# Convolution norm and output products moved into the attention loop; mixer tables ahead of the output products

## The edit

The convolution's chain is moved into the iterations: product with the gate at i = 12, sum of squares and root at i = 13, spread and scale at i = 14 and 15 (one PSUM bank, 3, in place of two), the high and low parts at i = 15 and 16, and the out1 products k = 4 to 7 of m = 0, 1, 2 at i = 16, 17, 18 ahead of the values' products. Turns of steps 10 to 15 are written as plain products with the identity. An added Sqrt of one element stands at the end of ScalarE's loop. In the mixer `mixer_tables_pe(i)` is put ahead of `mixer_back_pe(i - 2)`.

```diff
+    BARE = 10
     def pe_turn(g):
-                    e.transpose(ps[:, 5 + hh, j * P:(j + 1) * P], real_at(g, hh, j), ident[:, :])
+                    turned = ps[:, 5 + hh, j * P:(j + 1) * P]
+                    if g < BARE:
+                        e.transpose(turned, real_at(g, hh, j), ident[:, :])
+                    else:
+                        e.matmul(turned, real_at(g, hh, j), ident[:, :], start=True, stop=True)
     def pe_conv_spread(m):
-            ge(e, c1_y, m - 1)
-            e.matmul(ps[:, (4, 3)[m % 2], :], spread1[:, m * P:(m + 1) * P], ...)
+            ge(e, c1_y, m)
+            e.matmul(ps[:, 3, :], spread1[:, m * P:(m + 1) * P], ...)
     def act_conv_hi(m):
+            if m == 0:
+                e.wait_ge(n1_ok, 32)
 # the loop, TensorE
+                if i == 13:
+                    for m in range(4):
+                        pe_conv_sum(m)
                 if 2 <= i < 18:
                     pe_turn(i - 2)
+                if i in (14, 15):
+                    pe_conv_spread(2 * (i - 14))
                 if i < 12:
                     wide_pe(e, Unit(12 + i))
+                if i >= 16:
+                    out1_pe(e, i - 16, (4, 5, 6, 7), last=False)
                 if i >= 3:
                     pe_pv(i - 3)
-                if i == 14:
-                    for m in range(4):
-                        pe_conv_sum(m)
+                if i in (14, 15):
+                    pe_conv_spread(2 * (i - 14) + 1)
 # the loop, VectorE
                 if 2 <= i < 18:
                     dve_turn(i - 2)
-                if i == 17:
-                    dve_conv_inverse()
+                if i == 12:
+                    conv_dve(e, 3)
+                if i in (14, 15):
+                    dve_conv_scale(2 * (i - 14))
+                if i == 16:
+                    dve_conv_lo(2)
+                    dve_conv_lo(3)
...
                 if i >= 3:
                     dve_sums(i - 3)
-                if 4 <= i < 12 and i % 2:
+                if i in (14, 15):
+                    dve_conv_scale(2 * (i - 14) + 1)
+                if i == 13:
+                    dve_conv_inverse()
+                if i == 15:
+                    dve_conv_lo(0)
+                    dve_conv_lo(1)
+                if i in (5, 7, 9):
                     conv_dve(e, (i - 4) // 2)
 # the loop, ScalarE
+                if i == 13:
+                    act_conv_root()
                 if i < 16:
                     act_exp(i)
-                if i == 15:
-                    act_conv_root()
...
-                if i in (12, 13):
-                    act_conv_square(2 * (i - 12))
-                    act_conv_square(2 * (i - 12) + 1)
+                if i == 12:
+                    for m in range(4):
+                        act_conv_square(m)
+                if i in (15, 16):
+                    act_conv_hi(2 * (i - 15))
+                    act_conv_hi(2 * (i - 15) + 1)
+                if i == 17:
+                    act.did(e.activation(small[:, 3, 6:7], eps5[:, :], ACT.Sqrt))
 # behind the loop, TensorE
-            for m in range(4):
-                pe_conv_spread(m)
-            for m in range(3):
-                out1_pe(e, m, (4, 5, 6, 7), last=False)
+            out1_pe(e, 3, (4, 5, 6, 7), last=False)
             for p in range(4):
                 pe_out(p)
-            out1_pe(e, 3, (4, 5, 6, 7), last=False)
             for m in range(4):
                 out1_pe(e, m, (0, 1, 2, 3), first=False)
 # (act_conv_hi, dve_conv_scale and dve_conv_lo behind the loop are gone)
 # the mixer, TensorE
             if 1 <= i <= KT:
                 mixer_states_pe(e, i - 1)
+            if i < KT:
+                mixer_tables_pe(e, i)
             if i >= 2:
                 mixer_back_pe(e, i - 2)
-            if i < KT:
-                mixer_tables_pe(e, i)
```

More of the change, by code:

```diff
@@ L847, in pe_conv_spread @@
                 e.wait_ge(c1_inv, 1)
-            ge(e, c1_y, m - 1)
-            e.matmul(ps[:, (4, 3)[m % 2], :], spread1[:, m * P:(m + 1) * P], rt[0:16, 0:SEQ], start=True, stop=True)\
+            ge(e, c1_y, m)
+            e.matmul(ps[:, 3, :], spread1[:, m * P:(m + 1) * P], rt[0:16, 0:SEQ], start=True, stop=True)\
                 .then_inc(c1_b, 1)
@@ L917, in dve_conv_scale @@
             y = qkvb[:, 12 + m, REAL]
-            e.scalar_tensor_tensor(y, y, vec("out_norm", 4 + m), ps[:, (4, 3)[m % 2], :], ALU.mult,
+            e.scalar_tensor_tensor(y, y, vec("out_norm", 4 + m), ps[:, 3, :], ALU.mult,
                                    ALU.mult).then_inc(c1_y, 1)
@@ L1042, in attention1 @@
         elif who == "act":
-            act_conv_hi(0)
-            act_conv_hi(1)
             act_roots()
-            act_conv_hi(2)
-            act_conv_hi(3)
             for p in range(4):
@@ L1050, in attention1 @@
         else:
-            dve_conv_scale(0)
-            dve_conv_scale(1)
-            dve_conv_lo(0)
             dve_roots_sum()
[L1055 to L1059, removed]
             dve_roots()
```

## The computation

```python
# first block: x is [512, 1024] with 16 meta tokens ahead of it, 8 heads of 64
y_attn = forgetting_attention(q, k, v, log_f)              # 16 head pairs x query tiles on the chip
y_conv = b_gate * causal_depthwise_conv(c_gate * u, conv_w)
y = concatenate([head_rms_norm(y_attn, 8, out_norm_g[:512]),
                 head_rms_norm(y_conv, 8, out_norm_g[512:])])
h = h + y @ w_out                                          # "out1" in the kernel
...
# second block, state-space mixer, in chunks of 128 tokens
bu = einsum("tbgc,gpc->tbgp", u_chunk, bb)                 # input matrices
x = associative_scan(a, bu) + powers * x0
y = real(einsum("tbgp,gcp->tbgc", x, c)) + d_skip * u      # output matrices
g = gelu(y); val, gate = split(g @ w_glu); x = x + val * sigmoid(gate)
```

## The kernel as it stood

| | before |
|---|---|
| time, median of 3 runs | 2143.59 us (2141.41 to 2146.18) |
| the profiled execution | 2140.28 us, span 2138.1 us |
| mean granted TensorE clock | 0.970 |
| busy: TensorE / VectorE / ScalarE / GpSimd | 2039.1 / 1229.7 / 814.6 / 463.9 us |
| chain that ended last: TensorE / VectorE | 87% / 9% |
| its largest lines: L440 (unit products) / L612 (wide products) | 69% / 7% |
| end of the loop: values (L833) / out1 (L762) / spread (L849) | see the rows |

### Its profile

The page is one execution under the profiler, slowest core; times in us unless marked ns, Lnnn a source line. Parts: engine busy times, 40 slices in busy tenths (PEclk is TensorE's granted clock), DMA queues, the critical chain, the costliest instruction groups (busy, mean ns, idle before and its releaser), DMA issues.

```text
span 2138.1 us, 26620 instructions
## 1 busy us (share of the span) xinstructions
PE 2039.1 (95%) x9680; PEld 1621.2 (76%) x9680; DVE 1229.7 (58%) x1695; ACT 814.6 (38%) x1245; POOL 463.9 (22%) x626
## 2 busy tenths in 40 slices
PE   8999999999999879999999989999888999999988
PEld 8998688888887767877878877655664877877877
DVE  5445355556355994577375557533485577365555
ACT  4323232122135884344243235322364444243333
POOL 3200039998815451100000011011100100000010
PEclk9999699999999999999999999999897999999999
DMA  4221023264442322222223233212100222223222
GB/s 151 90 73 61 20 89 102 90 214 155 165 164 82 140 100 89 89 87 90 99 89 109 79 108 99 76 62 68 50 26 21 79 88 95 92 99 109 79 98 99
DMA packets 54866, 201.69 MB, mean 94 GB/s; under 512 B 6438, under 2 KB 6950, under 8 KB 53740
## 3 DMA queue, kind: packets, MB, share of 16 engines
q1 hardware_dynamic: 47132, 166.39, 23.3%
q0 software_dynamic: 7632, 33.91, 4.4%
HBM read 184.51 MB, written 15.77 MB: 94 GB/s over the span
## 4 chain that ended last, share of the span: by engine, by line
PE 87%; DVE 9%; ACT 1%; issue 1%; DMA 1%; POOLq 0%; POOL 0%; SPq 0%; DVEq 0%; ACTq 0%
PE ps L440 69%; PE ps L612 7%; PE ps L762 2%; PE ps L572 1%; PE ps L833 1%; PE ps L554 1%; DVE t L1779 1%; PE ps L1755 1%; DMA cp<-mix_cp 1%; PE ps L793 0%; PE ps L819 0%; DVE rstd L535 0%; DVE t L564 0%; PE ps L1746 0%; DVE pp L1595 0%
## 5 line engine op out<-in xcount | busy, mean ns | idle before, releaser
L440 PE MATMUL ps<-x_hi,w_hi 128*128 128x512 f32 x1280 | 512.3, 400 | 2.7 <-DVE w_lo L426 2.6
L440 PE MATMUL ps<-x_lo,w_hi 128*128 128x512 f32 x1280 | 507.6, 397 | 0.0
L440 PE MATMUL ps<-x_hi,w_lo 128*128 128x512 f32 x1280 | 505.4, 395 | 0.0
L426 DVE TENSOR_TENSOR w_lo<-raw,w_hi 128x1024 fp32r<-128x1024 f32 x308 | 401.1, 1305 | 175.2 <-ACT w_hi L422 174.8
L422 ACT ACTIVATE w_hi<-raw 128x1024 fp32r<-128x1024 f32 x308 | 321.7, 1048 | 215.5 <-DMA raw<-in_wstream 131.9
L440 PE MATMUL ps<-a_hi,w_hi 128*128 128x512 f32 x864 | 345.0, 399 | 10.8 <-DVE pp L1595 4.8
L440 PE MATMUL ps<-a_lo,w_hi 128*128 128x512 f32 x864 | 342.5, 396 | 0.0
L440 PE MATMUL ps<-a_hi,w_lo 128*128 128x512 f32 x864 | 342.4, 396 | 0.0
L440 PEld LDWEIGHTS ps<-x_hi,w_hi 128*128 128x128 f32 x1280 | 241.6, 189 | 84.0 <-issue 23.1
L440 PEld LDWEIGHTS ps<-x_hi,w_lo 128*128 128x128 f32 x1280 | 241.7, 189 | 55.5
L440 PEld LDWEIGHTS ps<-x_lo,w_hi 128*128 128x128 f32 x1280 | 241.4, 189 | 55.2 <-issue 1.2
(11 more groups left out here) (360 smaller groups left out, 2540.4 us busy)
## 6 DMA issues: line engine op xcount, KB each, us to landing
raw<-in_wstream SPq DMA_DIRECT2D x308, 512.0 KB, 3.3
ev<-mix_ev POOLq DMA_DIRECT2D x8, 1024.0 KB, 5.1
mix_cp<-c_p POOLq DMA_DIRECT2D x8, 640.0 KB, 3.4
cp<-mix_cp POOLq DMA_DIRECT2D x8, 640.0 KB, 6.7
mix_ev<-v_b POOLq DMA_DIRECT2D x8, 512.0 KB, 3.5
fall<-fall POOLq DMA_DIRECT2D x4, 544.0 KB, 5.4
h<-in_xT SPq DMA_DIRECT2D x4, 528.0 KB, 6.7
mix_ev<-e_r POOLq DMA_DIRECT2D x1, 2048.0 KB, 10.0
```

The lines of the kernel that those rows point to most:

```text
L426: e.tensor_tensor(w_lo[:, u.slot, :], raw[:, u.c % 2, :], w_hi[:, u.slot, :], ALU.subtract)\
L440: last = e.matmul(ps[:, bank, :], wt[:, u.slot, w], x[:, k0 + k, 0:SEQ], start=(k == 0 and n == 0), stop=(k == kt - 1 and n == 2))
```

## Expected

TensorE was taken to bound the attention where the change acts, VectorE the mixer. Attention -10 - 4 + 3 + 2 = -9 us and mixer -1.5 us total -10.5 us, so 2133 us, range 2123 to 2144.

## Measured

The edit cost 0.90% of the run time.

| | before | after |
|---|---|---|
| time, median of 4 runs | 2143.85 us (2141.41 to 2146.18) | 2163.39 us (2160.20 to 2165.57) |
| ratio to before, 95% interval | | 1.0090 (1.0078 to 1.0102) |
| profiled execution: time / span | 2140.28 / 2138.1 us | 2165.16 / 2163.3 us |
| mean granted TensorE clock | 0.970 | 0.966 |
| busy: TensorE / VectorE / ScalarE / GpSimd | 2039.1 / 1229.7 / 814.6 / 463.9 us | 2051.1 / 1229.0 / 817.4 / 466.0 us |

What follows compares the result with a forecast made beforehand.

Steps and rivals of the forecast that it cites:

- the mixer's term: Mixer: VectorE bounds it and waits 2.0 us for the states' products; turning earlier takes back 1 to 2, counted -1.5 us.
- The rival named: Attention: Sqrt and low-parts waits stall TensorE, clock stays half, plain products cost 7.5 us, 2151 us; chance of slower 0.12.
- The attention's term: Attention, 210 to 270 us: clock gain, filled idle, plain products and new idle together give -9 us.
- Time at the half clock: Attention, 210 to 270 us: fuller TensorE could shrink 41 us at half by up to 20; half counted, -10 us.
- Idle time filled: Attention, 210 to 270 us: moved work fills part of TensorE's 6.2 us idle, giving back 4 us.
- Plain products: Attention: 34 turns at 0.14 us become plain products at about 0.23 us at full clock, costing about 3 us.
- New idle behind the loop: Attention, behind the loop: one out1 group left to cover the heads' norm and first tile's split, charged 2 us.

## Looking back

### Why the prediction was wrong

**The main cause.** The kernel is 19.5 us slower because the exchanged calls in the mixer close a ring: the output products of tile i-2, which VectorE waits for, now stand behind the turn of tile i's matrices on TensorE, and that turn waits for a load that is issued only after VectorE has written the states of tile i-2. So each tile now takes the sum of VectorE's work, the load and TensorE's work: 19 us from output to output, where it was 14.7 us. With the exchange alone the kernel took 2168.95 us against 2144.47 us before, 24.5 us slower; with the whole change, but the loads issued earlier, it took 2130.82 us. The mixer itself took 144.7 us before, 171.3 us after, and 142.1 us with the exchange and early loads.

**The step that failed: the mixer's term.** The prediction counted -1.5 us for it. It read that VectorE bounds the mixer and waits only 2.0 us for the states' products, and concluded that turning earlier could take back 1 to 2 us of this. The step looked only at what the exchange lets go sooner. It did not ask what it puts off: the output products. Nor did it ask what the turn itself waits for. The trace before had the answer: by its view of the waits, TensorE stood 2.9 us in 4 pieces ahead of the turn for the load of ev, and 4.5 us in 4 pieces ahead of the small products behind the turn for that of cp. There these waits cost little, because the turn was last in the iteration and the output products that VectorE needed were already done. A short wait of an instruction tells nothing of what it would be if the instruction came earlier: the load's issue hangs on the states, so the wait for ev grew from 2.9 to 23.7 us as the turn moved ahead.

The gain that the step counted on was not the order's to give, either. The chain of the kernel before leads from a load of cp to one of the waits that it wanted to take back:

```profile
712.85 7.24 DMA cp<-mix_cp
720.13 3.45 PE ps L1321 x16
723.57 5.90 PE ps L440 x24
729.48 1.80 PE ps L1335 x16
731.30 0.69 DVE t L1119
```

The load holds back the small products (L1321), these the weight unit (L440) and the states' products (L1335), and these VectorE; two of the three waits, 1.4 of the 2.0 us, stand behind such a load. With the loads issued earlier the wait is gone in the old order too, and the mixer takes 142.4 us in the old order and 142.1 us in the new one. That the wait was gone after the change does not bear the step out: there the output products held VectorE instead.

The Trainium skill's page "Perfetto Trace Analysis" says in its section "Optimization Strategy" that the same gap, repeated through a stretch on the engine that should be saturated, can mean that a buffer for the next tile is lacking. The traces agree in part: the six new gaps of VectorE, 4.0 to 5.9 us each, are such bubbles, with the states as the late reader of the buffer; but no larger buffer was needed, only a release in two halves.

**The rival named was another one.** The forecast had a slower way, 2151 us, by a clock that stays at half in the attention. That did not happen: the mean clock over 210 to 270 us rose from 0.66 to 0.80 in the profiled execution. The slow way lay in the part of the change that had been given 1.5 us and no rival.

**The attention's term was near, in part by luck.** It was forecast at -9 us; with the attention part alone the kernel took 2136.85 us, 7.6 us less than before (ratio 0.9967, 0.9956 to 0.9978). Two of its pieces were off by about 2 us, one each way, so that they cancelled:

- Time at the half clock: forecast to be cut by half, from 41 us, for 10 us. In the profiled execution with the attention part alone the clocks over 210 to 270 us were 0.81, 0.76 and 1.00, which makes 2 x (0.19 + 0.24) x 20 = 17 us at half, 24 us less, so about 12 us. It varies: two other profiled kernels with the same attention code had 24 us at half, which gives back 8 us.
- Idle time filled: forecast 4 us. In the same execution TensorE was idle 4.5 us of the 60 instead of 6.2, so less than 2. The first spread now waits 2.2 us for a reciprocal of 3.3 us on VectorE, and the clock fell there.
- Plain products: forecast to cost 3 us. Written as turns again, the attention part took 2133.61 us, 3.2 us less, though the size is not sharp: against the median of the faster five of the ten executions with products it is 1.2 us. The price was taken from products of another shape (65 columns), 0.23 us at full clock; those with the identity (128 columns) took 0.25 us. The Trainium skill's page "Perfetto Trace Analysis", section "Transposes", says to use the transpose and not a standard matmul for a logical transpose. The trace agrees: 0.25 us each as a product, 0.14 us as a turn, at the full clock.
- New idle behind the loop: forecast 2 us. In the profiled execution with the attention part alone TensorE waited 0.9 us there, ahead of the turns of the normed heads.

These readings add to -12 - 2 + 3 + 1 = -10 us. In that execution the last addition to h ahead of the mixer comes only 6.45 us earlier than before (658.82 against 665.27 us), so some 3 us of losses are not placed.

### What to carry to other kernels

Before moving an instruction ahead in an engine's order, list what it waits for and when that is issued, and what will now stand behind it; if the issue hangs on an engine that waits for what stands behind, the move closes a ring, and the lap is the sum of its pieces. A load into a buffer with an early and a late reader is worth two semaphores, since the early reader's half can be refilled while the other is still in use; here that was worth 32.6 us with the exchanged order, and with the old order 1.1 us, which is not clear of the spread. Price every part of a combined change with a rival of its own, the small ones too.

### What was not expected of the hardware

The clock's fall and rise in the attention differ between executions of the same code. Over 210 to 270 us the mean clock was 0.80, 0.86, 0.89 and 0.80 in four profiled kernels whose attention is the same, and the time moves with the clock: of ten executions of the kernel with the attention part alone, the five with a mean clock of 0.975 or 0.976 over the whole launch took 2133.56 to 2135.33 us, the five with 0.971 to 0.974 took 2138.37 to 2142.20 us. Where in the launch their clocks differed is not recorded. In the profiled execution of the whole change it fell behind a stretch, 220 to 224 us, in which TensorE was busy 1.78 us, and it came back after TensorE had been busy without a gap from 224 to 246 us at the half level (1.2 GHz). In that with the attention part alone it fell behind the same stretch and rose for the first time at about 236 us. Why it differs stays open. The Trainium skill's page "TensorE: Matmul & The Clock Gate" names, in its part on the clock gate, two states of the clock, 1.2 and 2.4 GHz; the stretches agree where they are even (1.00 or 0.50).

The reciprocal on VectorE takes as long for 16 partitions as for 128: 3.33 us for 16x512 and 3.35 us for 128x512.
